# Three more gate/up pairs of a transformer trunk computed with seven block products, their token sums kept in the same two PSUM banks

**Profiler page.** How to read it: one execution, slowest core, us unless ns; L and a number is a source line. 1 busy time by engine, 2 the same in 40 slices (tenths; PEclk the granted TensorE clock), 3 DMA queues, 4 the chain that set the end, 5 groups by cost and what they waited for, 6 DMA issues and landing times. The chain is left out here.

```text
span 2131.3 us, 35973 instructions
## 1 busy us (share of the span) xinstructions
PE 2113.0 (99%) x12886; PEld 1853.7 (87%) x12886; DVE 1337.0 (63%) x1942; ACT 792.1 (37%) x1506; POOL 1548.8 (73%) x1398
## 2 busy tenths in 40 slices
PE   9999999999999999999999999999999999999998
PEld 7879988888888899998889998886878888999987
DVE  6986797595545476664386777356882546677533
ACT  5115412125223345541255552134362234555312
POOL 7767898567883778888768787785767556788874
PEclk9999999999999999999999999999999999999999
DMA  6333333223431233334323333332323212333332
GB/s 198 98 119 106 103 99 120 82 93 95 119 110 49 91 108 105 110 101 122 98 87 113 105 110 99 98 99 78 106 85 94 79 60 84 116 103 113 101 99 79
DMA packets 115412, 214.98 MB, mean 101 GB/s; under 512 B 12832, under 2 KB 14400, under 8 KB 115008
## 3 DMA queue, kind: packets, MB, share of 16 engines
q1 hardware_dynamic: 111024, 202.03, 30.7%
q10 hardware_dynamic: 4240, 10.99, 1.5%
HBM read 208.77 MB, written 4.19 MB: 100 GB/s over the span
## 5 line engine op out<-in xcount | busy, mean ns | idle before, releaser
L525 POOL TENSOR_TENSOR w_split<-w_raw,w_split 128x512 fp32r<-128x512 f32 (+1 forms) x502 | 691.9, 1378 | 42.7 <-ACT w_split L1791 1.2
L601 PE MATMUL ps<-x,w_split 128*128 128x512 f32 (+1 forms) x1830 | 707.5, 387 | 4.1 <-DVE arena L2196 2.7
L603 PE MATMUL ps<-x,w_split 128*128 128x512 f32 (+1 forms) x1830 | 698.9, 382 | 0.0
L602 PE MATMUL ps<-x,w_split 128*128 128x512 f32 (+1 forms) x1830 | 698.7, 382 | 0.0
L515 POOL TENSOR_SCALAR w_split<-w_raw 128x512 fp32r<-128x512 f32 x498 | 344.1, 691 | 368.7 <-PE ps L603 351.1
L810 PE MATMUL ps<-x,w_split 128*128 128x264 f32 (+1 forms) x1792 | 504.1, 281 | 4.4 <-issue 2.2
L812 PE MATMUL ps<-x,w_split 128*128 128x264 f32 (+1 forms) x1792 | 503.6, 281 | 0.0
L811 PE MATMUL ps<-x,w_split 128*128 128x264 f32 (+1 forms) x1792 | 502.0, 280 | 0.0
L601 PEld LDWEIGHTS ps<-x,w_split 128*128 128x128 f32 x1830 | 343.9, 188 | 82.5 <-issue 10.5
L603 PEld LDWEIGHTS ps<-x,w_split 128*128 128x128 f32 x1830 | 343.9, 188 | 67.2
L602 PEld LDWEIGHTS ps<-x,w_split 128*128 128x128 f32 x1830 | 344.0, 188 | 66.8 <-issue 1.4
(11 more groups left out here) (342 smaller groups left out, 2488.6 us busy)
## 6 DMA issues: line engine op xcount, KB each, us to landing
w_raw<-in_stream SPq DMA_DIRECT2D x758, 256.0 KB, 2.8
arena<-in_memT ACTq DMA_DIRECT2D x2, 1024.0 KB, 5.9
s_tables<-kv ACTq DMA_DIRECT2D x4, 512.0 KB, 3.0
arena<-s_tables ACTq DMA_DIRECT2D x4, 512.0 KB, 4.7
out<-h ACTq DMA_DIRECT2D x6, 256.0 KB, 2.6
h<-in_xT SPq DMA_DIRECT2D x4, 256.0 KB, 4.9
h<-in_xT SPq DMA_DIRECT2D x2, 512.0 KB, 6.2
w_raw<-in_stream SPq DMA_DIRECT2D x5, 128.0 KB, 5.1
```

What stands on the lines that cost most here:

```text
L525: pool.tensor_tensor(lo, x, hi.bitcast(F32), ALU.subtract).then_inc(split_ready if half else S("half_split"), 1)
L601: pe.matmul(dst, wh, xh, start=start, stop=False)
L602: pe.matmul(dst, wh, xl, start=False, stop=False)
L603: return pe.matmul(dst, wl, xh, start=False, stop=stop)
```

**Timings so far.**

- time, median of 3 runs: 2129.93 us (2129.13 to 2130.78)
- time of the profiled execution: 2133.41 us
- its span: 2131.3 us
- granted TensorE clock, mean: 0.998
- busy: TensorE / VectorE / ScalarE / GpSimd: 99% / 63% / 37% / 73%
- idle of TensorE ahead of all plain-tile matmuls (L601): 4.1 us
- idle of TensorE ahead of the matmuls of the seven products (L810): 4.4 us

**Task.**

```python
def rmsnorm(x, g):
    y = x * lax.rsqrt(jnp.mean(x * x, axis=-1, keepdims=True) + EPS)
    return y * g

def swiglu(h, w_gate, w_up, w_down):
    return (jax.nn.silu(h @ w_gate) * (h @ w_up)) @ w_down

for layer in range(2):
    h = h + 0.5 * swiglu(rmsnorm(h, ffn1_norm[layer]), ...)   # networks 0 and 2
    h = h + mixer(...)
    h = h + cross_attn(...)
    h = h + 0.5 * swiglu(rmsnorm(h, ffn2_norm[layer]), ...)   # networks 1 and 3
```

**Change tried.**

`SEVEN` names, for each network, the first pair that is taken in seven products. It goes from 3 to 2 in networks 1 and 3 (the third pair) and from 4 to 3 in network 2 (the fourth pair); network 0 is as before. So one pair in each of three networks changes from 48 matmuls of 512 columns to 84 of 264 or 248. The loop over plain pairs in VectorE's `seven`, which ran `token_low(f, "S3")` at p = 1, has no pass left where `at` is 2, so there the call is placed directly behind `token_add(f, "S3")`. The order of the other calls in `seven` follows from `at`: the evaluation of pair `at - 1` (`gate`, `silu`) is issued behind the first weight sums.

```diff
-SEVEN = {0: 14, 1: 3, 2: 4, 3: 3}
+SEVEN = {0: 14, 1: 2, 2: 3, 3: 2}
@@ VectorE, seven(f, gate, low_part)
                     if f == 2:
                         memory_root(1)
                     token_add(f, "S3")
+                    if at == 2:
+                        token_low(f, "S3")
                 else:
                     token_add(f, "S1")
                     token_low(f, "S1")
```

**Estimate beforehand.** The prediction took TensorE, busy 99% of the span, to bound the kernel. Delays of 8.6, 8.4 and 4.8 us in networks 3, 1 and 2 summed to 21.8 us, for 2151.7 us, slower, range 2146 to 2159.

**Effect.** The edit cost 0.85% of the run time.

The changed kernel takes 2148.81 us (median of 4 runs, 2147.57 to 2149.54), where the kernel before, run beside it, takes 2129.53 us: a ratio of 1.0085, 95% interval 1.0072 to 1.0097. It is 19 us slower.

A forecast was written before the change was run, and what follows sets the result against it.

The forecast's parts named there:

- the kernel gets slower, by about 22 us, to 2151.7 us: Whole kernel: first seven-product pairs end late by 8.6, 8.4 and 4.8 us in networks 3, 1 and 2, sum 21.8 us.
- each of the three pairs saves 1.1 us if nothing waits: TensorE, networks 1 to 3: plain pairs of about 11.0 us become 9.89 us, 3.3 us less in all without waits.
- the third sum starts where it did: VectorE, network 3: the third token sum starts at 1797.73, while the pair taken away starts at 1796.1.
- T1 starts 3.5 us behind the start of the third sum: Network 3: 1.20 us sum, 1.07 us ScalarE copy and 1.18 us low part put the first T1 at 1801.2.
- the chain from T1 to the T2 product takes 7.4 us, as before: First seven-product pair: the same VectorE-ScalarE chain stands after T1, 7.4 us, so T2 starts at 1808.6 in network 3.
- the next pair's T2 follows 9.9 us after the first: Network 3: next pair's T2 at 1818.5 instead of 1809.91, 8.6 us later; network 1, in the same order, 8.4 us.
- Network 2, forecast 4.8 us late: Low part ends at 1106.8, T2 starts at 1114.2, the next at 1124.1 instead of 1119.30: 4.8 us later.
- the chain ends at the T2 product: First seven-product pair: delay was counted only through T1, T2, T4, gate, silu and keep to the T2 product, 7.4 us.

**Why the prediction was right, and where its sizes were off.**

In a seven-product pair TensorE takes the products B11, T1, T2, B22, T3, B21 and T4 in this order. VectorE forms T1, T2 and T4 as sums of weights, and GpSimd T3; every operand is then rounded by ScalarE to a high part, and VectorE or GpSimd takes the low part. Four of the products are multiplied by token sums, formed once in a network.

**The main cause.** At the first seven-product pair of a network TensorE waits for a serial chain of VectorE, ScalarE and GpSimd: mean square, its root and reciprocal, the rest of the token sums, T1 (which shares a PSUM bank with the sums), T2 and T4, the evaluation of the pair before, T3, and the load of the next raw weights. The change takes one plain pair of 10.9 us out from beside this chain and shortens the chain by far less. TensorE's idle time ahead of the seven-product matmuls rose from 4.4 to 18.8 us, and networks 1, 2 and 3 took 7.2, 4.2 and 6.9 us longer, 18.3 us in the profiled executions, where the medians differ by 19 us. In network 3 the chain from the matmul of the mean square to the first T2 product went from 22.3 us (1787.57 to 1809.91) to 19.4 us (1796.82 to 1816.21); 10.9 - 2.9 = 8.0 us is what T2 came late, and less the 1.0 us by which a seven-product pair is shorter than a plain one it leaves 7.0 us, where 6.9 us were lost. Network 1 goes the same way (8.0 us late, 7.2 us lost). In network 2 T2 came 3.5 us late, which leaves 2.5 us; the rest of its 4.2 us was lost behind T2, 1.1 us of it in the first pair (11.0 us from its T2 to the next, 9.9 us before).

**Shown by runs.** With the third sum moved behind T1, in other banks, the kernel took 1.0057 of the time before instead of 1.0085 to 1.0091. With the copies of the first products and T3's rounding moved up instead, so that the next weights load earlier, it took 1.0057 as well. Both only reorder the first pair's chain, and each gives back 7 us in the three networks. With TensorE's pause filled by other matmuls, the clock no longer falling in it, the time was unchanged (1.0091). The steady part isn't the cause either: the joins of the first two pairs lie 9.7 us apart after (1825.25 to 1834.99), 9.9 to 10.0 us before.

**That the kernel gets slower, by about 22 us, to 2151.7 us:** right in direction, and the measured 2148.8 us is 2.9 us under it. For the three networks 21.8 us were forecast, and 18.3 us were found. The reading behind it, that what ran beside the last plain pair now stands in TensorE's way, holds.

**That each of the three pairs saves 1.1 us if nothing waits:** a plain pair took 10.9 us (48 matmuls, 0.227 us from one to the next), a steady seven-product pair 9.9 us, so 1.0 us each. No run showed this gain by itself.

**That the third sum starts where it did, in network 3 1.6 us after the place where the pair taken away began:** it started 0.6 us after that place (1805.90, the last plain pair ending at 1805.35), 1.1 us sooner. On the chain ahead of it VectorE's last step of a pair's evaluation took 0.69 us instead of 1.36 and a copy 0.22 us instead of 0.64; GpSimd, which ran there before, stood idle from 1799.5 to 1808.7, though no run shows by itself that this is the reason. In network 2 the third sum's low part came 1.3 us sooner than taken.

**That T1 starts 3.5 us behind the start of the third sum:** measured 3.6 us in networks 1 and 3.

**That the chain from T1 to the T2 product takes 7.4 us, as before:** this term was too large, 6.7 us in networks 1 and 3 and 6.4 us in network 2. T1, a subtraction of two SBUF tiles, took 1.73 to 1.78 us before, overlapping GpSimd's work, and 1.05 us after; in network 2, where GpSimd was idle, 0.70 us.

**That the next pair's T2 follows 9.9 us after the first, 8.6 us late in network 3 and 8.4 us in network 1:** it came 8.3 and 8.0 us late, but this nearness is luck. The first T2 came 1.7 us sooner than forecast in network 3 (10.9 us behind the end of the last plain pair that both kernels have, not 12.5), and the first pair took 11.3 us instead of 9.9. The kernel before has the same slow first pair there (11.1 us, and in network 1 10.9 us in both kernels), so it adds nothing to the loss, and the networks end 6.9 and 7.2 us late. Network 2, forecast 4.8 us late, lost 4.2 us by luck too: its first T2 came 2.3 us sooner than forecast, and 1.7 us of that was lost again behind it.

**That the chain ends at the T2 product:** this step was incomplete. A second branch runs from T1 through T4, silu and T3's low part to the load of the second pair's weights, its T1 and T2, and the join before the first pair's T4 product. In the changed kernel both branches end nearly together: with the T2 product alone brought forward, by 1.2 to 2.0 us, TensorE waited up to 1.9 us at the T4 product instead, and the time stayed at 1.0091. Only with T3 rounded earlier too was the time won. The trace before showed this branch: its chain of waits went through the low part of T3 (1809.61), the load (2.89 us) and the next T1 (1813.96).

**What stays open.** None of the reorderings gave back more than some 7 of the 18.3 us, and together they didn't add: with T1 ahead of the third sum, T4 and the second pair's T1 came behind it, and TensorE waited 0.9 to 2.1 us at T3 instead. Whether an order exists in which these pairs can be taken in seven products without loss wasn't found out; one that was not tried is to let VectorE join the first pair's products ahead of the second pair's T1.

**What to carry to other kernels.**

When work is taken from the busiest engine at the head of a stage, ask what ran beside it: a fixed chain of the other engines may have been just covered, and then every microsecond saved there comes back as a wait. Follow the chain of waits of the kernel before past the first product that waits, through the reload of buffers to the second round, because a second branch of nearly the same length takes over as soon as the first is shortened. Two reorderings that each win 7 us needn't win 14: here one of them put the third sum ahead of work that the other had brought forward.

**What the hardware showed.**

After the pause of 4.5 us ahead of the first seven-product pair TensorE resumed at half clock: 0.50 granted from 1810 to 1814 in network 3, the lower of its two levels (1.2 GHz), and 264-column matmuls 0.22 us apart instead of 0.12. After a pause of 1.1 us and one of 1.85 us in network 2 it stayed at 1.00. The length of the pause alone doesn't decide it: with the third sum apart TensorE paused 2.31 us in networks 1 and 3 alike, and the clock was 1.00 behind it in network 1 (751 to 758) and 0.58 on average in network 3 (1804 to 1808). The Trainium skill, TensorE: Matmul & The Clock Gate, section on the HAM clock gate, says that "the default state is throttled, and activity releases the throttle"; the trace agrees, 0.50 behind the pause and 1.00 in the same place with the pause filled. It cost nothing in the changed kernel, since the two slow products ended before the T2 product was free to start. It does cost once the chain is shorter: with T3 rounded earlier, in network 1 at a granted clock of 0.50 (753 to 758), the T2 product started at 758.8, 1.0 us behind the end of its low part (757.8), because the T1 product was still running.

The subtraction of T1, with both inputs in SBUF, took 0.70 us with GpSimd idle, 1.05 us when it began 0.5 us before the end of a GpSimd operation (1808.73 to 1809.99), and 1.73 us when it began 0.1 us after the start of one of 1.29 us. In the second case GpSimd's next operation, begun at 1809.95 while T1 still ran, took 1.73 us where it takes 1.28 us in network 2. The Trainium skill, SBUF — State Buffer, section Who interferes with whom, says that such an instruction contends with a GpSimd instruction that reads SBUF; these times agree.
